# Decoder layer on one core: each sample's value sum moved ahead of the same step's state-space products

**Trace summary.** The page is one execution under the profiler, slowest core; times in us unless marked ns, Lnnn a source line. Parts: engine busy times, 40 slices in busy tenths (PEclk is TensorE's granted clock), DMA queues, the critical chain, the costliest instruction groups (busy, mean ns, idle before and its releaser), DMA issues.

```text
span 2076.9 us, 48724 instructions
## 1 busy us (share of the span) xinstructions
PE 2067.2 (100%) x19202; PEld 2052.7 (99%) x19202; DVE 1351.0 (65%) x1433; ACT 1014.5 (49%) x1293; POOL 479.8 (23%) x526
## 2 busy tenths in 40 slices
PE   9999999999999999999999999999999999999999
PEld 9999999999999999999999999999999999999999
DVE  7566567775555767776759978665555555555555
ACT  6654344444444545654456575554443444434443
POOL 0686414420000206765306630110000000000000
PEclk9999999999999999999999999999999999999999
DMA  7997789988897799769969986678887888878874
GB/s 250 277 268 234 259 256 281 277 265 258 250 270 219 234 289 289 234 189 331 315 204 302 269 246 196 190 249 275 268 257 245 256 269 266 260 244 261 263 219 158
DMA packets 442477, 526.45 MB, mean 253 GB/s; under 512 B 41520, under 2 KB 423392, under 8 KB 439552
## 3 DMA queue, kind: packets, MB, share of 16 engines
q1 hardware_dynamic: 427184, 507.59, 79.1%
q0 software_dynamic: 3248, 11.62, 1.6%
q10 hardware_dynamic: 11936, 5.72, 1.2%
HBM read 506.75 MB, written 105.04 MB: 295 GB/s over the span
## 4 chain that ended last, share of the span: by engine, by line
PE 90%; DMA 4%; DVE 3%; issue 1%; POOL 1%; SPq 1%; ACT 1%; DVEq 0%; ACTq 0%; POOLq 0%
PE pa L1561 29%; PE pa L1566 29%; PE pa L1562 29%; DMA qb<-q_dram 2%; DVE w_lo L1091 1%; DMA raw<-in_w_in 1%; DMA ku<-in_cache_kv_w 0%; PE pb L1764 0%; POOL prod L2196 0%; DMA yt_v<-y_dram 0%; DVE xg_lo L1108 0%; ACT vu L870 0%; DMA x_rows<-in_x_prompt 0%; POOL vu L2227 0%; SPq L425 0%
## 5 line engine op out<-in xcount | busy, mean ns | idle before, releaser
L1091 DVE TENSOR_TENSOR w_lo<-raw,w_hi 128x1024 fp32r<-128x1024 f32 x735 | 939.5, 1291 | 512.5 <-ACT w_hi L666 507.9
L666 ACT ACTIVATE w_hi<-raw 128x1024 fp32r<-128x1024 f32 x735 | 766.5, 1053 | 642.8 <-PE pa L1566 547.7
L1561 PE MATMUL pa<-xg_hi,w_hi 128*128 128x264 f32 x3960 | 925.0, 278 | 0.0
L1562 PE MATMUL pa<-xg_lo,w_hi 128*128 128x264 f32 x3960 | 917.0, 276 | 0.0
L1561 PEld LDWEIGHTS pa<-xg_hi,w_hi 128*128 128x128 f32 x3960 | 749.0, 189 | 6.5 <-issue 4.8
L1562 PEld LDWEIGHTS pa<-xg_lo,w_hi 128*128 128x128 f32 x3960 | 749.2, 189 | 0.2
L1566 PE MATMUL pa<-xg_hi,w_lo 128*128 128x264 f32 x3960 | 527.4, 276 | 0.5 <-DVE w_lo L1091 0.5
L1566 PEld LDWEIGHTS pa<-xg_hi,w_lo 128*128 128x128 f32 x3960 | 484.2, 189 | 0.7 <-DVE w_lo L1091 0.7
L1561 PE MATMUL pa<-act_hi,w_hi 128*128 128x264 f32 x1632 | 378.4, 276 | 0.0
L1562 PE MATMUL pa<-act_lo,w_hi 128*128 128x264 f32 x1632 | 377.9, 276 | 0.0
L1562 PEld LDWEIGHTS pa<-act_lo,w_hi 128*128 128x128 f32 x1632 | 308.5, 189 | 0.0
(11 more groups left out here) (360 smaller groups left out, 1406.9 us busy)
## 6 DMA issues: line engine op xcount, KB each, us to landing
raw<-in_ffn_w_up SPq DMA_DIRECT2D x172, 512.0 KB, 6.0
raw<-in_ffn_w_gate SPq DMA_DIRECT2D x171, 512.0 KB, 5.1
out_kv_s<-in_cache_kv_w SPq DMA_DIRECT2D x165, 512.0 KB
raw<-in_ffn_w_down SPq DMA_DIRECT2D x160, 512.0 KB, 4.7
raw<-in_w_in SPq DMA_DIRECT2D x152, 512.0 KB, 5.5
raw<-in_w_out SPq DMA_DIRECT2D x32, 512.0 KB, 4.7
raw<-in_w_ssm_branch SPq DMA_DIRECT2D x16, 512.0 KB, 4.5
raw<-in_ffn_w_down SPq DMA_DIRECT2D x16, 384.0 KB, 4.1
```

Source lines behind the costliest of these rows:

```text
L666: act.activation(w_hi[:, slot], raw[:, slot], ACT.Copy).then_inc(hi_ready, 1)
L1091: dve.tensor_tensor(w_lo[:, slot], raw[:, slot], w_hi[:, slot].bitcast(f32), ALU.subtract).then_inc(lo_ready, 1)
L1561: pe.matmul(out, wh, in_order(hi), start=first, stop=False)
L1562: pe.matmul(out, wh, in_order(lo), start=False, stop=False)
```

**Timings so far.**

| | value |
|---|---|
| time, median of 3 (lowest to highest) | 2078.41 us (2077.36 to 2078.73) |
| the profiled execution: its own time, span | 2078.71 us, 2076.9 us |
| TensorE busy (PE), share | 2067.2 us, 100% |
| VectorE busy (DVE) | 1351.0 us, 65% |
| ScalarE busy (ACT) | 1014.5 us, 49% |
| GpSimd busy (POOL) | 479.8 us, 23% |
| DMA, mean | 253 GB/s |

**Reference program.**

```python
# one layer, 256 prompt tokens and 8 sample tokens that share the weights (float32)
x = x + 0.5 * swiglu(rmsnorm(x), ...)                 # feed-forward 1
z = rmsnorm(x) @ w_in                                 # q, k, v, u, gate_a, gate_s
att   = attention(q, k, v, caches)                    # the samples read 3 caches of keys and values
y_ssm = s5_ssm(u, state, ...)                         # complex diagonal state space, 64 groups
s_out = gelu(y_ssm) * sigmoid(gelu(y_ssm) @ glu_w + glu_b)
merged = sigmoid(gate_a) * (att @ w_attn_branch) + sigmoid(gate_s) * (s_out @ w_ssm_branch)
x = x + merged @ w_out
x = x + 0.5 * swiglu(rmsnorm(x), ...)                 # feed-forward 2

# a sample's attention, for each of the 3 head groups:
s = einsum('bshe,bsjhe->bhsj', q, kg) * ATT_SCALE
o = einsum('bhsj,bsjhe->bshe', softmax(s), vg)        # its sum over j is the "value sum"; the groups are merged
```

**Change tried.** The value sum of step k moves from one or two slabs behind the step's state products to a place right ahead of them and of the previous step's read-out. Its result goes to another PSUM bank, and the semaphores that guard the bank follow. VectorE's addition of the new token moves ahead of its turn of the state. ScalarE scales the values one slab sooner, SyncE loads them one slab sooner, and the first half of the state-space result's loads moves from the last `gates_b` iteration into the attention branch. GpSimd's sequence is not edited.

```diff
-    PV = YD + 2 * YW
+    PV = YS + 2 * YW
...
 # SyncE
-            def values_in(i, h):
+            def values_in(i, n):
 
-                if not below(i, 1):
-                    sync.wait_ge(pv_done, 2 * i + h - 1)
+                k, h = 2 * i + n, n % 2
+                if not below(k, 2):
+                    sync.wait_ge(pv_done, k - 1)
...
             def gates_b(i, ph=PH["gates_b"]):
-                opening = below(i, 1)
+                opening, at_end = below(i, 1), isinstance(i, int) and i == ph.iters - 1
                 for j in range(8):
                     put(ph, i, j, cols(w_in, 512 * (j % 4), 512, GOFF + D + i * 512 + 256 * (j // 4)))
-                    if j in (0, 4) and not opening:
-                        values_in(i, j // 4)
                     if j in ((3, 7) if opening else (1, 5)):
                         table_in(i, j // 4)
+                    if j in ((7,) if opening else (3,) if at_end else (3, 7)):
+                        values_in(i, j // 4 + 1)
...
-                    if isinstance(i, int) and i == ph.iters - 1 and j < 4:
-                        load_y(0, 2 * j)
-                        load_y(0, 2 * j + 1)
...
             def attn_branch(i, ph=PH["attn_branch"]):
                 for g in range(4):
                     put(ph, i, g, cols(A["w_attn_branch"][0], 0, 512, (4 * i + g) * 256))
+                    if i == 0:
+                        load_y(0, 2 * g)
+                        load_y(0, 2 * g + 1)
...
 # ScalarE
-                    if j == 3:
+                    if j == 2:
                         scale_values(2 * i + 1, 1, i)
-                    if j == 7 and not last:
+                    if j == 6 and not last:
                         scale_values(2 * i + 2, 0, i + 1)
...
-                    if last and j == 6:
+                    if last and j == 5:
                         act.wait_ge(pv_read, NS)
...
 # VectorE
-                dve.tensor_tensor(att_v[:, :, bass.ds(NT + k, 1)], pb[:, 0, PV:PV + NSLOT, None],
+                dve.tensor_tensor(att_v[:, :, bass.ds(NT + k, 1)], pb[:, 2, PV:PV + NSLOT, None],
...
                             read_y(k - 1)
+                        add_values(k)
                         state_turn_in(k, j // 4)
                     last = at_end and j == 5
-                    if last:
-                        add_values(NS - 1)
                     if j in ((2, 6) if opening else (1, 5)):
                         state_turn_back(2 * i + j // 4, j // 4, last)
-                    if j in ((2, 6) if opening else (2, 5)) and not last:
-                        add_values(2 * i + j // 4)
...
 # TensorE
             def y_products(k):
...
+                if k == SC - 1:
+                    pe.wait_ge(pv_read, NS)
...
             def state_products(k):
...
-                    pe.wait_ge(pv_read, k)
...
             def value_sums(k):
 
                 pe.wait_ge(v_sum_ready, k + 1)
-                pe.wait_ge(sv_ready, 2 * k + 2)
+                if k:
+                    pe.wait_ge(y_read, k - 1)
+                    pe.wait_ge(pv_read, k)
                 for hh in range(NSLOT):
-                    ins = pe.matmul(pb[:, 0, PV + hh:PV + hh + 1], vu[3 * (k % 2)][:, hh * HD:(hh + 1) * HD], ones[:, 0:1],
+                    ins = pe.matmul(pb[:, 2, PV + hh:PV + hh + 1], vu[3 * (k % 2)][:, hh * HD:(hh + 1) * HD], ones[:, 0:1],
                                     start=True, stop=True)
                 ins.then_inc(pv_done, 1)
...
             def gates_b(i, ph=PH["gates_b"]):
...
                     slab_products(ph, i, j, j // 4, xg_hi, xg_lo, KS * (j % 4), KS, j % 4 == 0, j % 4 == 3)
-                    if j in ((2, 6) if i == 0 else (2, 5)):
-                        value_sums(2 * i + j // 4)
                     if j in ((1, 5) if i == 0 else (0, 4)):
                         k = 2 * i + j // 4
+                        value_sums(k)
                         if k:
                             y_products(k - 1)
                         state_products(k)
```

More of the change, by code:

```diff
@@ L492, in new_rows @@
                         n_stored[0] += 16
-            def values_in(i, h):
-                if not below(i, 1):
-                    sync.wait_ge(pv_done, 2 * i + h - 1)
+            def values_in(i, n):
+                k, h = 2 * i + n, n % 2
+                if not below(k, 2):
+                    sync.wait_ge(pv_done, k - 1)
                 for g, (_, dil) in enumerate(GROUPS):
-                    src = caches[g].rearrange("b t (m r) h d -> b t m r (h d)", r=dil)[bass.ds(2 * i + h, 1), 1, :, 0, :]
+                    src = caches[g].rearrange("b t (m r) h d -> b t m r (h d)", r=dil)[bass.ds(k, 1), 1, :, 0, :]
                     sync.dma_start(vu[3 * h + g][:], src.rearrange("o m c -> (o m) c")).then_inc(vu_loaded[h], 16)
```

**Estimate beforehand.** TensorE was taken to bound the kernel, busy the whole span. New waits of 13 us against 3.2 us won give about 10 us more, 12 with one or two clock dips: 2090 us, 2083 to 2100 in 8 of 10 cases.

**Outcome.** The kernel now needs 0.66% more time.

The changed kernel took 2092.19 us (median of 6 runs, 2088.74 to 2094.56), the kernel before 2077.74 us beside it (6 runs, 2077.17 to 2078.73): a ratio of 1.0066, 95% interval 1.0056 to 1.0077. The change costs about 14 us.

A forecast was written before the change was run, and what follows sets the result against it.

The forecast's parts named there:

- The main cause: Gate stage: TensorE's moved value sum waits for GpSimd's additions, made only after the state is written; new waits 13 us.
- The step of the longest wait: Behind the second step, GpSimd's additions end at 1117.91, TensorE arrives near 1113.8 and waits about 4 us.
- The first one: New wait of TensorE in the first handover of the gate stage: 1 us.
- The other five waits: Five later steps: TensorE waits 2.6 us for the additions, less 1 us given back by GpSimd's earlier state work: 1.6 us each.
- The clock: TensorE's granted clock dips behind the new waits: one or two dips of 1.8 us, making about 10 us more into 12.
- The saving of 3.2 us: Gate stage: TensorE's old 1.42 us wait on GpSimd's additions and about 1.76 us of lower clock go with the sums' old place.
- scaling one slab sooner cannot help: Scaling and loads of the values one slab sooner gain nothing while GpSimd writes the state last.
- The moved result loads: The result's loads move to a stage where no wait on them was read in the profile; no cost booked.

**Why the prediction was right, and where it was not.**

Forecast were 2090 us with a range of 2083 to 2100; measured 2092.19.

**The main cause is as forecast.** GpSimd writes a step's turned-back state first and adds the next sample's three value groups after it, and the change placed TensorE's value sum, and behind it the next state products, behind these additions. They became part of the ring that runs from one step's state products to the next. TensorE waited for them in seven of eight steps, 9.4 us in the trace, and what the lower clock cost grew from 1.8 to 6.8 us. With one of the two additions (2.13 us) left out of the changed kernel, it took 2077.72 us, the time of the kernel before (2077.51 us). With the value sums alone moved it took 2110.33 us, and with all but that move 2078.54 us.

**The step of the longest wait held.** The forecast put the wait behind the second step, where only three slabs lie between two steps, at about 4 us; it is 3.94 us. The first one, forecast at 1 us, is 1.24 us.

**The other five waits were sized too large.** Forecast were five of 1.6 us, 8 us in all; measured are 0.29, 1.24, 0.79, 1.24 and 0.69 us, 4.25 us in sum. At the full clock a step of the ring takes 14.70 us, while TensorE's own work takes 13.20 us (read in the kernel with one addition left out): 1.50 us more, near the forecast, of which at most 1.24 us shows as waiting. In three of these steps a slab ran at the lower clock, which fills part of what would have been waiting.

**The clock was sized too small.** Forecast were one or two dips of 1.8 us; measured are three stretches that cost 3.4 (around the long wait), 1.7 and 1.7 us. TensorE's products there start 0.22 us apart instead of 0.11, the lower of its two levels, 1.2 instead of 2.4 GHz. The Trainium skill, "TensorE: Matmul & The Clock Gate", section "What's actually happening", says that the gate passes half or all of the pulses and that activity opens it; the trace agrees in the two levels, and in that the stretches follow waits. The two errors nearly cancel: new waits and dips were forecast at 13 and 2 us, and are 9.4 and 6.8 us. That the total came so close is in part luck.

**The saving of 3.2 us is not in the times.** The forecast booked the old wait of 1.42 us and the 1.76 us of lower clock behind it as won, because both went with the old place of the sums. They are gone from the trace of the changed kernel, and the 12.4 us of its stage are counted after that saving. But the place was not the reason: with the sums in their old place and only the loads and the scaling sooner both are gone too. There the stage is only 1.3 us shorter, and the kernel took 2078.54 against 2077.51 us, a ratio of 1.0003 (0.9993 to 1.0012): new waits of 0.8 to 0.9 us on a table's load and on VectorE stand in their place. And most executions of the kernel before did not have the lower clock at all. The traced one lists a granted clock of 0.999 over the whole kernel, as 1.76 us of 2077 give; of the 19 timed beside the experiments 17 list 1.000.

**That scaling one slab sooner cannot help was wrong.** The reason given was that the state is written last, so the additions would not start sooner. It left out that behind the moved sums the scaled values would have come after the state: with the sums moved alone, GpSimd waited up to 3.0 us per step for ScalarE's scaling, the kernel waited 19.9 us for additions, and took 2110.33 us. The sooner loads and scaling together are worth 18 us there. The trace speaks for the scaling: ScalarE never waited for a value tile in it, and came late to the scaling, behind the rounding of a slab that had itself waited up to 1.64 us for TensorE. No kernel was timed with the scaling alone sooner, so whether the loads have to move with it stays open.

**The moved result loads** were held to be off the path, and are: from the last read-out to the end both traces take 877.5 us.

The trace accounts for 12.4 us in the stage; the medians lie 14.5 us apart. Most of the remaining 2 us may be the 1.76 us of lower clock in the trace of before, which most executions of that kernel lack; for the six timed in the first comparison the clock was recorded only in the traced one, so this is not shown. More lower clock in the changed kernel's other executions does not explain it alone: those at 2092.30 and 2093.52 us list the same 0.997 as the traced one at 2088.74 us.

**What to carry to other kernels.**

Before an operation is moved ahead of another in an in-order engine's sequence, follow who produces its input, and whether that producer works on it only after it has fed the operation that is now behind: if so, the producer's extra work enters the ring between them and is paid in every step. Compare the ring's length with the bottleneck engine's own work per step (here 14.70 against 13.20 us), not the engines' busy shares: GpSimd was busy for 23% of the span, and 2.1 us of its work in each step made the difference between 2092 and 2078 us. A part of a change that is worth nothing alone can be worth much behind another part (here 18 us), so judge the parts together and apart.

**What the runs showed of the hardware that was not expected.**

The length of a single wait does not tell whether TensorE's clock falls. In the traced execution of the kernel with one addition left out a wait of 1.72 us had no lower clock behind it (1.00 from 1104 to 1127); in the kernel before a wait of 1.42 us had one (0.84 over 11 us); in the changed kernel a wait of 1.24 us before 1102.87 had none (1.00 from 1104 to 1113), and an equal one before 1148.98 did (0.79 from 1150 to 1158). Nor does the clock fall with the wait: read in windows of 1 us it stayed at 1.00 through the waits before 1148.98 and 1179.56 and fell to 0.50 only some 2.3 us after each, at about the end of the thin products. Only in the longest wait, 3.94 us, did it fall before the wait was over.
